# Two RMS norms whose root factor is applied to the next stage's products instead of to its inputs

## What was changed

For norms 1 and 2, the inputs of the next stage become `x` times the norm's weights, without the root. ScalarE (`gained_high`) and VectorE (`gained_low`) cut them into two parts tile by tile, inside the loop that adds the stage before to `x`. The sums of squares of the last two tiles follow the first product instead of preceding it. The reciprocal of the root goes to `rstd`, and VectorE multiplies the products by it: the even products of `ffn_up` ahead of the Silu, the products of `ffn_down` (which stands for the factor of the odd products of `ffn_up`), and the products of `ple_gate` ahead of the Sigmoid. The Silu and the Sigmoid then run in place, and VectorE releases the PSUM bank. The eight products of `w_ple`, which stood ahead of the first gate product, come behind the second one. The copy of `lru_gate_w` stays behind the root of norm 2 on ScalarE's queue, now without the high parts between.

```diff
--- before.py
+++ after.py
@@ -287,6 +287,7 @@
+SCALED_BEHIND = (1, 2)
 USED0, _n = {}, 0
 for _name, _count in (("mv", 2), ("ffn_down", 2 * KD), ("lru_out", KD), ("peer0_experts", KEYS),
                       ("fox_v", 4), ("peer1_experts", KEYS)):
@@ -649,7 +650,7 @@
         def norm_row(i):
-            return ms[:, 2, 0:T] if i == 6 else mm[:, 2, 0:T]
+            return ms[:, 2, 0:T] if i in (1, 6) else mm[:, 2, 0:T]
         def ple_out(j):
@@ -804,7 +805,7 @@
                         out_taken(pe, last_on(b, OUT0[stage] - 1))
                 if t >= 2:
                     norm_sum(i, t - 2)
-                if t == KD - 1:
+                if t == KD - 1 and i not in SCALED_BEHIND:
                     norm_sum(i, KD - 2)
                     norm_sum(i, KD - 1)
@@ -836,6 +837,9 @@
                     dst_ = bank(OUT0[stage] + t if out_of is None else out_of(t))[0:m, 0:T]
                     if t == 0 and after_norm is not None:
                         S.did(first_product(dst_, q, ws, after_norm), "outs")
+                        if after_norm in SCALED_BEHIND:
+                            norm_sum(after_norm, KD - 2)
+                            norm_sum(after_norm, KD - 1)
                     else:
                         S.did(three_passes(dst_, q, ws, acts), "outs")
                     if norm is not None:
@@ -1109,13 +1113,15 @@
             pe.wait_ge(sem("p_loaded"), 16)
             pe.wait_ge(sem("mod0_taken"), 1)
+            dense("ple_gate", 2, after_norm=2, norm=4)
             for t in range(2):
                 w = slot(TILE_AT["ple", t])
                 for b in range(4):
                     ins = group(ple_out(4 * t + b),
                                 [(w[:, k * 512 + b * P:k * 512 + (b + 1) * P], pTs[:, k, :]) for k in range(2)])
                 ins.then_inc(sem("ple_ready"), 1)
-            dense("ple_gate", 8, after_norm=2, norm=4)
+            pe.wait_ge(sem("norm_root"), H_NORMS.index(2) + 1)
+            dense("ple_gate", 8, first=2, norm=4)
             pe.wait_ge(sem("lru_gates_loaded"), 16)
@@ -1372,6 +1378,10 @@
                     S.did(act.activation(pleg[:, k, :], x[:, k, :], ACT.Square, scale=v("g_final", k, k + 1)),
                           "gained_squares")
+            def gained_high(i, k, gain):
+
+                S.did(act.activation(hs[:, 0, k, :], x[:, k, :], ACT.Copy, scale=gain[:, k:k + 1]), "h_high")
+
             def root(i):
                 at = H_NORMS.index(i)
                 if i == 4:
@@ -1387,7 +1397,7 @@
             def high_parts(i):
                 for k in range(KD):
-                    act.wait_ge(sem("h_scaled"), KD * H_NORMS.index(i) + k + 1)
+                    act.wait_ge(sem("h_scaled"), KD * [n for n in H_NORMS if n not in SCALED_BEHIND].index(i) + k + 1)
                     if i <= 2:
                         ins = act.activation(hs[:, 0, k, :], hf[:, k, :], ACT.Copy)
                     else:
@@ -1526,24 +1536,25 @@
             for k in range(KD):
                 ahead("w_out", min(k + 1, KD - 1))
                 square(1, k, "w_out")
+                gained_high(1, k, v("g_ffn"))
+            act.dma_start(pTs, pT).then_inc(sem("p_loaded"), 16)
+            ahead("ffn_up", 0)
             root(1)
-            act.dma_start(pTs, pT).then_inc(sem("p_loaded"), 16)
-            high_parts(1)
             for j in range(FFG):
                 ahead("ffn_up", 2 * j)
-                if j >= 2:
-                    out_taken(act, OUT0["ffn_up"] + 2 * (j - 2) + 1)
-                evacuate(OUT0["ffn_up"] + 2 * j, up[:, j % 2, :], ACT.Silu)
+                out_taken(act, OUT0["ffn_up"] + 2 * j)
+                S.did(act.activation(up[:, j % 2, :], up[:, j % 2, :], ACT.Silu), "up_active")
             for k in range(KD):
                 ahead("ffn_down", min(3 * k + 3, 23))
                 square(2, k, "ffn_down")
+                gained_high(2, k, v("g_ple"))
+            ahead("ple_gate", 0, 1)
             root(2)
-            ahead("ple_gate", 0, 0)
-            high_parts(2)
             act.dma_start(lgw, lru_gate_w).then_inc(sem("lru_gates_loaded"), 16)
             for j in range(KD):
                 ahead("ple_gate", j)
-                evacuate(OUT0["ple_gate"] + j, pleg[:, j, :], ACT.Sigmoid)
+                out_taken(act, OUT0["ple_gate"] + j)
+                S.did(act.activation(pleg[:, j, :], pleg[:, j, :], ACT.Sigmoid), "ple_gated")
                 if j:
                     square(4, j - 1)
             square(4, KD - 1)
@@ -1789,6 +1800,10 @@
                     S.settle()
                     stt(rstd[:, :], final_rstd, D * EPS, mm[:, 3, 0:T], ALU.mult, ALU.add, "norm_means")
                 dve.wait_ge(sem("norm_root"), at + 1)
+                if i in SCALED_BEHIND:
+                    S.did(dve.reciprocal(rstd[:, :], rstd[:, :]))
+                    S.settle()
+                    return
                 S.did(dve.reciprocal(norm_row(i), rstd[:, :]))
                 S.settle()
                 for k in range(KD):
@@ -2069,7 +2084,13 @@
                 ts(c5, c3, 4.0, None, ALU.mult, None, "lru_rate")
-            def residual(stage, gate=None, beside=None, scale=None):
+            def gained_low(i, k, gain):
+
+                dve.wait_ge(sem("h_high"), KD * H_NORMS.index(i) + k + 1)
+                stt(hs[:, 1, k, :], x[:, k, :], gain[:, k:k + 1], hs[:, 0, k, :].bitcast(F32), ALU.mult, ALU.subtract,
+                    "h_low")
+
+            def residual(stage, gate=None, beside=None, scale=None, rows=None, norm_gain=None):
                 for j in range(KD):
                     if scale is not None:
@@ -2077,12 +2098,20 @@
                         S.settle()
                     n = OUT0[stage] + j
                     src = bank(n)
+                    if rows is not None:
+                        tt(src, src, rows, ALU.mult)
+                        S.settle()
                     if gate is None:
                         tt(x[:, j, :], src, x[:, j, :], ALU.add, taken(n))
                     else:
                         stt(x[:, j, :], src, gate[:, j:j + 1], x[:, j, :], ALU.mult, ALU.add, taken(n))
                     if beside is not None:
                         beside(j)
+                    if norm_gain is not None and j:
+                        gained_low(norm_gain[0], j - 1, norm_gain[1])
+                if norm_gain is not None:
+                    S.settle()
+                    gained_low(norm_gain[0], KD - 1, norm_gain[1])
             def add_mods(name, place_=0):
@@ -2099,13 +2128,23 @@
                                                        in1=sums_, op0=ALU.mult, op1=ALU.add)
                     ins.then_inc(sem("mod_tiles_added"), 1)
-            residual("w_out", beside=lambda j: add_mods("w_out", j))
+            residual("w_out", beside=lambda j: add_mods("w_out", j), norm_gain=(1, v("g_ffn")))
             norm(1, v("g_ffn"))
+
+            def up_scaled(j):
+
+                n = OUT0["ffn_up"] + 2 * j
+                tt(up[:, j % 2, :], bank(n), rstd[:, :], ALU.mult, taken(n))
+
+            up_scaled(0)
             for j in range(FFG):
                 add_mods("ffn_up", j)
                 if j == 2:
                     lru_rate()
-                out_taken(dve, OUT0["ffn_up"] + 2 * j)
+                if j + 1 < FFG:
+                    S.settle()
+                    up_scaled(j + 1)
+                dve.wait_ge(sem("up_active"), j + 1)
                 n = OUT0["ffn_up"] + 2 * j + 1
                 src = bank(n)
                 tt(ffact[:, j % 2, :], src, up[:, j % 2, :], ALU.mult, taken(n))
@@ -2115,11 +2154,21 @@
             finish_gains(0)
             S.settle()
             tt(modg[:, 0:8], modg[:, 0:8], v("g_final"), ALU.mult)
-            residual("ffn_down", beside=lambda j: add_mods("ffn_down", j))
+            residual("ffn_down", beside=lambda j: add_mods("ffn_down", j), rows=rstd[:, :], norm_gain=(2, v("g_ple")))
             norm(2, v("g_ple"))
-            dve.wait_ge(sem("ple_ready"), 2)
+
+            def gate_scaled(j):
+
+                n = OUT0["ple_gate"] + j
+                tt(pleg[:, j, :], bank(n), rstd[:, :], ALU.mult, taken(n))
+
+            gate_scaled(0)
             for j in range(KD):
-                out_taken(dve, OUT0["ple_gate"] + j)
+                if j + 1 < KD:
+                    gate_scaled(j + 1)
+                if j == 0:
+                    dve.wait_ge(sem("ple_ready"), 2)
+                dve.wait_ge(sem("ple_gated"), j + 1)
                 tt(ple_out(j), ple_out(j), pleg[:, j, :], ALU.mult)
                 S.settle()
                 tt(x[:, j, :], ple_out(j), x[:, j, :], ALU.add, "x_parts")
```

## The computation

```python
def _rmsnorm(x, gain):
    y = x * lax.rsqrt(jnp.mean(x * x, axis=-1, keepdims=True) + NORM_EPS)
    return y * gain
...
    x = x + mixed @ w_out

    h = _rmsnorm(x, g_ffn)                                # norm 1
    x = x + (jax.nn.silu(h @ w1) * (h @ w3)) @ w2         # 1024 -> 2816 -> 1024

    gate = jax.nn.sigmoid(_rmsnorm(x, g_ple) @ w_ple_gate)   # norm 2
    x = x + gate * (p_i @ w_ple)
    return x                                              # then norm 4, and the second block
```

## Where the time went without the edit

| what | value |
|---|---|
| time, median of three runs | 2625.87 us (2620.86 to 2628.91) |
| profiled execution | 2629.1 us, span 2627.3 us |
| granted TensorE clock, mean | 0.968 of full speed |
| busy share: PE, PEld, DVE, POOL, ACT | 95%, 88%, 71%, 48%, 46% |
| chain that ended last: PE, DVE, POOL, issue, ACT, DMA | 73%, 10%, 7%, 7%, 2%, 1% |

### One profiled run, no edit

One profiled execution on the slowest core, in us unless ns is written; L12 is line 12 of the kernel. 1 busy time (PEld: TensorE's weight loads), 2 busy tenths in 40 slices (PEclk: granted clock), 3 DMA queues, 4 the chain that ended last, 5 costly groups with the idle time before them and its releaser, 6 DMA issues.

```text
span 2627.3 us, 46922 instructions
## 1 busy us (share of the span) xinstructions
PE 2492.1 (95%) x18074; PEld 2302.9 (88%) x18074; DVE 1871.1 (71%) x3279; ACT 1217.3 (46%) x2088; POOL 1249.2 (48%) x506
## 2 busy tenths in 40 slices
PE   7999799989699999999999999999999999999999
PEld 7898798979689999998888888888999999888887
DVE  4658799478827969997677774662797999655555
ACT  5335333354444544444444444554544444444444
POOL 4437587846277987773000003446798767200000
PEclk8899899989799999999999997999999999999999
DMA  4225466654155555446877783334555555566664
GB/s 160 95 73 187 174 236 245 245 211 138 47 163 171 177 177 155 159 154 193 264 250 255 256 264 90 104 99 148 176 181 176 154 154 156 174 192 191 192 192 145
DMA packets 125918, 457.92 MB, mean 174 GB/s; under 512 B 13969, under 2 KB 14353, under 8 KB 125585
## 3 DMA queue, kind: packets, MB, share of 16 engines
q1 hardware_dynamic: 125424, 450.73, 53.7%
q10 hardware_dynamic: 288, 4.33, 0.4%
HBM read 453.95 MB, written 1.05 MB: 173 GB/s over the span
## 4 chain that ended last, share of the span: by engine, by line
PE 73%; DVE 10%; POOL 7%; issue 7%; ACT 2%; DMA 1%; SPq 0%; POOLq 0%; DVEq 0%; ACTq 0%
PE ms L1231 27%; PE mm L1191 18%; PE mm L777 17%; POOL low L1736 7%; PE ms L1212 3%; PE mm L784 2%; DVE work L2098 1%; DVE work L1769 1%; DVE parts L1812 1%; DVE work L1775 1%; DMA ring<-w_ple_gate 1%; DVE parts L1769 1%; DVE hs L1775 1%; PE mm L890 1%; PE mm L792 1%
## 5 line engine op out<-in xcount | busy, mean ns | idle before, releaser
L1736 POOL TENSOR_TENSOR low<-ring,high 128x1024 fp32r<-128x1024 f32 (+1 forms) x502 | 1249.0, 2501 | 1012.0 <-ACT high L1413 853.0
L1615 ACT ACTIVATE high<-ring 128x1024 fp32r<-128x1024 f32 x506 | 535.8, 1059 | 356.2 <-PE ms L1231 321.8
L1191 PE MATMUL mm<-hs,high 128*128 128x256 f32 x4096 | 522.5, 280 | 3.4 <-ACT high L1413 3.4
L1231 PE MATMUL ms<-high,wts 128*128 128x512 f32 x2048 | 510.6, 391 | 0.0
L1191 PEld LDWEIGHTS mm<-hs,high 128*128 128x128 f32 x4096 | 488.9, 188 | 3.8 <-issue 3.8
L2260 DVE TENSOR_TENSOR low<-ring,high 128x1024 fp32r<-128x1024 f32 x256 | 313.3, 1225 | 247.9 <-ACT high L1615 247.9
L1231 PEld LDWEIGHTS ms<-high,wts 128*128 128x128 f32 x2048 | 384.2, 188 | 83.0
L777 PE MATMUL mm<-hs,high 128*128 128x256 f32 x2608 | 349.9, 289 | 9.1 <-DVE work L1769 8.8
L1413 ACT ACTIVATE high<-ring 128x1024 fp32r<-128x1024 f32 (+1 forms) x252 | 258.6, 1031 | 211.5 <-PE mm L777 125.5
L777 PEld LDWEIGHTS mm<-hs,high 128*128 128x128 f32 x2608 | 328.6, 196 | 15.0 <-issue 13.1
L1191 PE MATMUL mm<-hs,low 128*128 128x256 f32 x2048 | 276.6, 277 | 11.8 <-POOL low L1736 11.7
(11 more groups left out here) (305 smaller groups left out, 2894.0 us busy)
## 6 DMA issues: line engine op xcount, KB each, us to landing
ring<-w_peer_experts SPq DMA_DIRECT2D x512, 512.0 KB, 3.6
work<-w_mod SPq DMA_DIRECT2D x48, 512.0 KB, 4.4
ring<-w_late_mods SPq DMA_DIRECT2D x48, 512.0 KB, 4.5
ring<-w_ffn_up SPq DMA_DIRECT2D x44, 512.0 KB, 4.4
ring<-w_peer_q SPq DMA_DIRECT2D x32, 512.0 KB, 3.5
ring<-w_fox_in SPq DMA_DIRECT2D x32, 512.0 KB, 3.5
ring<-w_lru_in SPq DMA_DIRECT2D x22, 512.0 KB, 3.5
ring<-w_gates SPq DMA_DIRECT2D x16, 512.0 KB, 3.6
```

Of the source, the lines that this page charges most:

```text
L1191: ins_ = pe.matmul(mm[:, s_ % BANKS, 0:T], w_[:, k * P:(k + 1) * P], hs[:, b_, k, :], start=pass_ == 0 and k == 0, stop=pass_ == 2 and k = ...
L1231: ins_ = pe.matmul(ms[:, 2 * c + half, :], wts[:, s_ % 3, b_, c * P:(c + 1) * P], v_[:, half * 512:(half + 1) * 512], start=s_ == 0 and pa ...
L1615: act.activation(high[:, (q0 + i) % CUT, :], ring[:, n_ % RAW, :], ACT.Copy) \
L1736: pool.tensor_tensor(low[0:rows, cut_slot, 0:width], ring[0:rows, raw_slot, 0:width], high[0:rows, cut_slot, 0:width].bitcast(F32), ALU.su ...
```

## Measured

The edit cost 0.59% of the run time.

The changed kernel took 2637.89 us (median of five runs, 2637.0 to 2643.93), against 2621.93 us before (five runs, 2618.82 to 2628.91). The ratio is 1.0059 with a 95% interval of 1.0046 to 1.0072: slower by 0.6%. The profiled execution took 2637.05 us with a span of 2635.3 us.

The account below looks back on a forecast made before the run. It took TensorE's chain of waits around the two norms as the bound. Terms -6 + 1.5 + 1.5 + 1.5 = -1.5 us gave 2624 us, within 2614 to 2635 us.

Parts of the forecast that it names:

- -6 us at norm 1: Norm 1: inputs cut early let TensorE's first product end near 305 us, about 10 us sooner; about 6 us survive.
- +1.5 us in ffn_up: ffn_up: the added multiplication by the root, about 0.44 us a step, mostly hides; 1.5 us charged.
- +1.5 us in ffn_down: ffn_down: VectorE gets two more operations a tile; 1.5 us charged.
- +1.5 us in the gate stage: Norm 2 and gate: no gain expected; later w_ple products and gate tiles charged 1.5 us, against some 8 us for TensorE alone.
- this path: Gate stage: w_ple products end near 543 us, 9 us later; third and fourth tiles load only then, delaying the first Sigmoid.
- the copy at about 533 us: Gate stage: the large gate copy of 533.17 us stays about where it is.
- what keeps part of the gain: ffn_up: VectorE's long run of small rate operations before TensorE resumes at 341.61 us; about 6 of 10 us survive.
- the other half of this charge: ffn_down: one of VectorE's two more operations a tile, together charged 1.5 us.
- The way to slower that was named: No addition in ffn_up hides, 22 times 0.44 us, and the gate stage slips a further 5 us: about 2638 us; slower 0.18.

## Looking back

### Why the prediction was wrong

I forecast 2624 us, about as before, as a sum of four terms: -6 us at norm 1, +1.5 us in ffn_up, +1.5 us in ffn_down and +1.5 us in the gate stage. The traces show -6.6, +6.4, +3.5 and +6.9 us: the gain of norm 1 came out in size, though for the most part not where I had looked for it, and every charge was too small. The measured ratio is 1.0059 (1.0046 to 1.0072).

**Main cause: the gate stage, whose weight tiles come later.** It took 54.6 us from the last addition behind ffn_down to the last one behind the gate, against 47.8 us before. The eight w_ple products now stand behind two gate products and free the first of their two ring slots at 544.18 us, so the third gate tile is issued at 544.20 us instead of 530.46 us, and lands 7.1 us after that, beside a 4 MB copy on ScalarE's queue. ScalarE cuts that tile ahead of the first Sigmoid and stands idle for 12.92 us. With the w_ple products put back in front alone the kernel came from 1.0059 to 1.0025 (1.0013 to 1.0037) times the time before; with that and the copy moved behind the tiles it came to 1.0006 (0.9997 to 1.0016), with the stage at 42.9 us. The slip lies ahead of the stage's first addition to x: it came 26.0 us behind the last addition of ffn_down, against 16.6 us before, and 14.4 us with the w_ple products put back in front, with the additional multiplications still in. The slip is thus the late loads. How much of the 42.9 us is owed to the late copy, from which the kernel before would gain too, was not measured.

**The step that failed.** The prediction named this path: late w_ple products, late tiles, a late first Sigmoid. What failed is the size of the gate stage's term: it charged 1.5 us for a delay that it did not follow from tile to tile, and 6.9 us came of it. It let the w_ple products end near 543 us; their first half, which frees the third tile's slot, ended at 544.18 us and the second half at 547.6 us, and the fourth tile was issued at 547.65 us. It also left the copy at about 533 us. The root that precedes it now waits for sums that stand behind the first gate product, so the copy was issued at 537.93 us, 9.3 us behind the last addition of ffn_down instead of 7.8 us, and was still under way when the late tiles were issued. The late slots and the copy cannot be mended one by one: with only the w_ple products put back in front the stage still took 51.1 us, with only the copy moved behind the tiles 51.7 us.

**Norm 1: right in size by luck, and lost in the stage behind.** The term for ffn_up failed nearly as far as that for the gate: 6.4 us for 1.5 us. The first product of ffn_up ended at 308.24 us, not near 305 us: VectorE's last low parts and its modulation sums stood ahead of the last addition to x (303.12 us, 1.6 us later than before). Still, at the third of VectorE's 22 steps in ffn_up the kernel was 6.6 us ahead, close to the 6 us forecast. That is luck: at the second step (322.11 us, 323.41 us before) it was 1.3 us ahead, and the other 5.3 us came in the small rate operations between the two. I had taken these for what keeps part of the gain. Four of them took 2.1 to 2.4 us each before, with GpSimd busy, and none took over 0.25 us after, with GpSimd idle from 329.06 to 336.00 us. One such operation and GpSimd's work, before and after:

```profile
333.29 4.93 POOL L1736 TENSOR_TENSOR low<-ring,high 128x1024 fp32r<-128x1024 f32 x2 [0.41 <-ACT high L1413]
333.35 2.37 DVE L1769 TENSOR_TENSOR lruc<-lruc 128x11 f32<-128x11 f32 x1
```

```profile
330.60 0.17 DVE L1780 TENSOR_TENSOR lruc<-lruc 128x11 f32<-128x11 f32 x1
336.00 11.35 POOL L1747 TENSOR_TENSOR low<-ring,high 128x1024 fp32r<-128x1024 f32 x4 [6.95 <-ACT high L1423]
```

At the first product of ffn_down it was 0.2 us ahead. Half of the lead, 3.3 us, went in the steps from the third to the last: 116.6 us instead of 113.3 us, and 116.5 to 116.6 us in all six further kernels that were run. The other 3.1 us went in the last cut, 3.9 us instead of 0.74 us. The addition itself hid as forecast in the long steps. In five short ones, in which VectorE waits for nothing, it did not: they took 2.65 us instead of 2.32 us, about 1.7 us in all (an estimate, five times the difference). VectorE's timeline of one long step before, and of one after:

```profile
366.34 0.41 DVE L1769 TENSOR_TENSOR work<-mm,work 128x256 f32<-128x256 f32 x1
366.78 2.04 DVE L1812 CAST parts<-work 128x256 fp32r<-128x256 f32 x1
368.86 2.51 DVE L1769 TENSOR_TENSOR parts<-work,parts 128x256 fp32r<-128x256 f32 x1
```

```profile
364.22 0.41 DVE L1780 TENSOR_TENSOR work<-mm,rstd 128x256 f32<-128x256 f32 x1
364.55 0.41 DVE L1780 TENSOR_TENSOR work<-mm,work 128x256 f32<-128x256 f32 x1
364.99 1.73 DVE L1827 CAST parts<-work 128x256 fp32r<-128x256 f32 x1
366.76 2.51 DVE L1780 TENSOR_TENSOR parts<-work,parts 128x256 fp32r<-128x256 f32 x1
```

The multiplication takes its 0.41 us, and the copy behind it is shorter by nearly that, 1.73 us instead of 2.04 us: it ends at 366.72 us, as GpSimd's instruction beside it ends at 366.56 us. The whole group takes 5.05 us after and 5.03 us before. The Trainium skill, page "SBUF — State Buffer", section "Who interferes with whom", says that a VectorE instruction with two SBUF inputs, and copies in the two-port modes, contend with GpSimd instructions that read SBUF, while one with at most one SBUF input, outside those modes, does not. By that rule, the trace agrees: the products that read PSUM and SBUF took 0.41 us beside a busy GpSimd, the copy and the subtraction from SBUF 1.7 to 2.5 us, and in a step in which they did not wait, 0.29 and 0.43 us. Why the steps lost the rest of the 3.3 us was not isolated. That ScalarE's cuts wait for VectorE is not the reason: with one more tile cut ahead of that wait, VectorE took the same 116.6 us from the third step to the last.

The last cut does not meet GpSimd by chance. GpSimd's last work ahead of ffn_down, before and after:

```profile
443.88 7.13 POOL L1736 TENSOR_TENSOR low<-ring,high 128x1024 fp32r<-128x1024 f32 x3 [0.92 <-ACT high L1413]
```

```profile
450.25 4.85 POOL L1747 TENSOR_TENSOR low<-ring,high 128x1024 fp32r<-128x1024 f32 x2 [2.89 <-ACT high L1423]
```

Before, GpSimd was done at 451.01 us and the last cut began at 454.78 us. Now ScalarE hands over two tiles behind its last Silu, GpSimd works on them until 455.10 us, and the cut that begins at 451.46 us runs beside it. It took 3.9 us in all five further kernels that keep this order, and 1.9 us with one more tile cut ahead.

**ffn_down: the term was 3.5 us and not 1.5 us.** The multiplication by the root, 0.43 us, stands ahead of each addition to x. Behind the addition come the modulation sums, and behind those the loads of the next weight tiles, so I read the 0.43 us as coming back turn by turn. With the multiplication left out the stage took 69.2 us, against 73.2 us changed (71.0 to 73.8 us in six executions with the multiplication) and 69.8 us before. VectorE's low parts of the early cut, which I had counted as the other half of this charge, cost nothing visible there.

**The way to slower that was named.** It gave 2638 us, which was met, but by other terms: it let 22 multiplications in ffn_up go unhidden (9.7 us), of which only those in the short steps were seen to (about 1.7 us), and gave the gate stage 5 us beyond the charge, which it did (6.9 us in place of 1.5 us).

### What to carry to other kernels

When products are moved behind others, ask first which buffers they free: tiles that wait for those slots move with them, and everything in the same in-order queue behind them. A large copy on another queue belongs where no tile on the critical path is in flight; here it met the third, fourth or fifth tile, whichever was issued beside it. And a gain at the head of a stage counts only as far as the stage keeps it: VectorE's steps in ffn_up took 116.6 us instead of 113.3 us and its last cut 3.9 us instead of 0.74 us, and a head start of 6.6 us ended as 0.2 us. A difference of the forecast size is no proof of its path either, as most of this one arose in other operations.

### What the runs showed of the hardware

The copy on ScalarE's queue slowed loads on SyncE's queue more than I had counted: a 512 KB tile took 13.23 us (the fourth tile, before), 7.1 us (the third, changed) or 8.8 us (the fifth, with the w_ple products first) beside it. The third tile took 3.6 us with the copy issued later, all else as in the changed kernel; for the other two this was not isolated. The Trainium skill, page "DMA: Bandwidth & Descriptors", section "Queues, rings and completion order", says that the two queues are rings on the same 16 DMA engines, which take turns between them; the trace agrees, in that a tile beside the copy took two to nearly four times as long as one without.
